# Two in-place weight differences of the down stage moved from VectorE to GpSimd's queue, in an eight-core decoder layer

## The chip, the cores and the metric

The kernel runs on the 8 cores of one Trainium2 chip, the same program on each core with its own tokens, and no core talks to another. Each core has five engines that run side by side and meet at semaphores: TensorE (PE, matmul; its weight loads are listed as PEld), VectorE (DVE), ScalarE (ACT), GpSimd (POOL) and SyncE (SP), and 16 DMA engines. POOL and SP also issue transfers. The metric is the time of the slowest core in microseconds; lower is better. A difference of 2% (some 46 us) is what a verdict goes by.

## The reference, cut to what matters

One decoder layer on 8192 prompt tokens and 1024 sample tokens: two gated token mixers, cross-attention to 256 memory tokens, a squared-ReLU MLP with `h + square(relu(rmsnorm(h) @ w_up)) @ w_down`, and a last RMSNorm. Model width is 2048, MLP width 8192. The change lies in the product with `w_down` alone. A core has 1152 tokens (1024 prompt, 128 sample), held with features on the 128 partitions and tokens along the free dimension.

## The kernel before, in words

The order of work on each engine is written out by hand as lists of units (`pe_order`, `act_order`, `dve_order`). Each unit raises its engine's one counter (`pe_unit`, `act_op`, `dve_op`) by one, and a wait names the unit whose number must have been reached. Each engine runs its list in order, so a unit that waits holds back all behind it.

The MLP runs in four passes `fg` of 2048 hidden features. A pass has an up part, 16 units `("up", fg, j)` of some 7.8 us of matmuls, and then a down part, 8 blocks `m` of 256 output features each. After an up unit VectorE applies the ReLU (`ur`, L1462), ScalarE squares (`us`, L1128), and for every second unit VectorE forms sums and differences of the hidden values (`h1` to `h4`, L1492 to L1502).

A down block is a product of 2x2 blocks done with 7 products in place of 8. The products `("dm", fg, m, i)` (L950, 16 matmuls of 288 columns each) are issued in the order `PRODS = (2, 5, 1, 4, 3, 7, 6)`. The weight slab of a block has four quarters of 1024 columns. VectorE makes from it:

- `wp` (L1472) and `w1` (L1477): three sums of quarters, written into a third buffer, `sum_slot`. Product 2 waits for `w1`.
- `w3` and `w4` (L1484): two differences, written in place into quarters 2 and 3 of the slab. Only products 7 and 6, the last two of the block, read them.
- `d1` to `d7` (L1513, L1517, L1521): the seven products added to or taken from the accumulated output. Product 4 waits for `d2`, product 3 for `d5`, product 7 for `d1`, and the first three products of the next block for `d4`, `d3` and `d7`.

`wbuf` has three slots. Two take slabs in turn (up and down), the third holds the sums. The slab of block m+1 therefore goes where the slab of block m-1 was, and its transfer is issued by GpSimd (L574) once product 6 of block m-1 is done. GpSimd's own queue is a sorted list of such issues, each behind one wait on `pe_unit`; in this stage it holds nothing else. The transfers cast float32 to bf16, 1024 KB each on the SBUF side.

In the last pass TensorE has a short unit `st3` (L962, 18 matmuls of one column) ahead of product 6 of every block but the first, for the last norm's sum of squares.

Of the kernel before, what the change touches and what calls it, by code (L numbers as in the profile page):

```python
# [9 lines left out]
ALU = mybir.AluOpType  # L10
# [19 lines left out]
BLK = 1024  # L30
# [133 lines left out]
def dve_order():  # L164

    o = [("c", i) for i in range(4)] + [("X", k) for k in range(KC)]
    o += [("rc", 0), ("dg", 0), ("dgh",), ("c", 4), ("c", 5), ("rr",)]
    o += [("mn", q) for q in range(4)] + [("mrc",), ("mdg",)]
    o += [("ln", i) for i in range(9)]

    def tiles(*ts):
        return [(n, t) for t in ts for n in (("lg", "lb") if t < 8 else ("lg", "lf", "lb"))]

    def cx(c):
        return [("t1", c), ("t1h", c)], [(n, c) for n in ("p01", "p2", "ps", "ph", "a1", "a1s", "a2", "a2s", "cr")]

    for n in CXBU:
        c = int(n[2])
        if n[:2] == "cx":
            a, b = cx(c)  # L180
            if c == 0:
                o += tiles(0, 1) + a + tiles(2, 3) + b + tiles(4)
            elif c == 1:
                o += a + tiles(5, 6) + b + tiles(7, 8)
            else:
                o += a + b
        else:
            o += [(m, c) for m in ("yb", "z01", "z2", "zr", "zs", "zrs", "ya")]
    for jj in range(8):
        j = 2 * jj  # L190
        o += [("g", j, 0), ("g", j + 1, 0), ("g", j, 1), ("g", j + 1, 1)]
        o += [("Kb", j), ("Ko", j), ("Kb", j + 1), ("Ko", j + 1)]
        o += [("ma", j), ("mc", j), ("mm", j), ("ma", j + 1), ("mc", j + 1), ("mm", j + 1)]
    o += [("r1", k) for k in range(KC)] + [("rc", 1)]
    o += [("qs",)] + [("q", 0, c) for c in range(4)]
    for p in range(4):
        o += [("mx", 0, p), ("nm", 0, p)]
    for h in range(1, 4):
        o += [("smx", h - 1), ("snm", h - 1)]
        if h == 1:  # L200
            o.append(("ri", 0))
        o += [("sri", h - 1), ("spn", h - 1)]
        if h == 1:
            o.append(("pn", 0))
        o += [("q", h, c) for c in range(4)]
        o += [("pvc", h - 1, 1), ("mx", h, 0), ("nm", h, 0), ("pvc", h - 1, 3)]
        for k in range(KC):
            o.append(("xo", h - 1, k))
            if k in (3, 6, 9):
                o += [("mx", h, k // 3), ("nm", h, k // 3)]  # L210
            if k == 11:
                o += [("ri", h), ("pn", h)]
    o += [("smx", 3), ("snm", 3), ("sri", 3), ("spn", 3), ("pvc", 3, 1), ("pvc", 3, 3)]
    for k in range(KC):
        o.append(("xp", k))
        if k % 2 == 0:
            o.append(("xn", 2, k))
    o += [("xsa", 0), ("xsa", 1), ("xns",), ("rc", 2), ("dg", 2)]
    for fg in range(4):
        for c in range(8):  # L220
            if c == 7:
                o += [("wp", fg, 0), ("w1", fg, 0)]
            o.append(("ur", fg, 2 * c))
            if c:
                o += [(n, fg, c - 1) for n in ("h1", "h2", "h3", "h4")]
            o.append(("ur", fg, 2 * c + 1))
        o += [(n, fg, 7) for n in ("h1", "h2", "h3", "h4")]
        for m in range(8):
            o += [(n, fg, m) for n in ("w3", "w4", "d2", "d5", "d1", "d4", "d3")]
            if m < 7:  # L230
                o += [("wp", fg, m + 1), ("w1", fg, m + 1)]
            o += [("d7", fg, m), ("d6", fg, m)]
            if fg == 3 and m:
                o.append(("ss", m - 1))
    o += [("ss", 7), ("rc", 3), ("dg", 3)] + [("y", k) for k in range(KC)]
    return o


def slab_order():
# [62 lines left out]
def build_program():  # L302
# [31 lines left out]
    PE = {n: i + 1 for i, n in enumerate(pe_order())}  # L334
    ACT = {n: i + 1 for i, n in enumerate(act_order())}
    DVE = {n: i + 1 for i, n in enumerate(dve_order())}
    slabs = slab_order()
    slab_at = {s[0]: i for i, s in enumerate(slabs)}

# [32 lines left out]
    with es:  # L372
# [41 lines left out]
        wbuf = sb("wbuf", [P, NB, SLAB], BF16)  # L414
# [52 lines left out]
        def sem(name):  # L467
            return es.enter_context(nc.semaphore(name))

        pe_unit, act_op, dve_op = sem("pe_unit"), sem("act_op"), sem("dve_op")  # L470
        const_in, lnv_in, mem_in = sem("const_in"), sem("lnv_in"), sem("mem_in")
        gn_in, ident_in, wsp_in = sem("gn_in"), sem("ident_in"), sem("wsp_in")
        v_in = [sem("v_in%d" % i) for i in range(4)]
# [74 lines left out]
        @block.gpsimd  # L548
        def _(e):

            for i in range(4):
                if i >= 2:
                    e.wait_ge(dve_op, DVE["X", 3 * i - 5])
                e.dma_start(out=wbuf[:, i // 2, (i % 2) * 2048:(i % 2) * 2048 + 2048],
                            in_=W["w_vx"][i // 2, :, (i % 2) * 2048:(i % 2) * 2048 + 2048]).then_inc(v_in[i], 16)
            e.wait_ge(dve_op, DVE["X", 8])
            loads = []
            for i, (name, w, row, last) in enumerate(slabs):
                if i < 2:
                    continue  # L560
                need = PE[slabs[slab_before(i)][3]] if i >= NB else 0
                loads.append((need, i, "w", i))
            for i, u in enumerate(kv_units):
                need = PE[kv_units[i - NKV]] if i >= NKV else PE["mix", 0]
                loads.append((need, PE[u], u[0], i))
            for need, _, what, i in sorted(loads, key=lambda x: (x[0], x[2] != "w", x[1])):
                if need:
                    e.wait_ge(pe_unit, need)
                if what == "w" and i == NB:
                    e.dma_start(out=WsT, in_=wsp[:, :, :, :]).then_inc(wsp_in, 16)  # L570
                    e.dma_start(out=triu_b, in_=triu[:, :]).then_inc(wsp_in, 16)
                if what == "w":
                    name, w, row, _ = slabs[i]
                    e.dma_start(out=wbuf[:, slab_slot[i], :], in_=W[w][row, :, :]).then_inc(w_in[slab_slot[i]], 16)  # L574
                else:
                    _, h, b = kv_units[i]
                    src = ck if what == "k" else cv
                    if i == 0:
                        e.wait_ge(conv_out, 32)
                    e.dma_start(out=kvr[i % NKV], in_=src[h, b, :, :]).then_inc(kv_in[i % NKV], 16)  # L580

        @block.tensor
        def _(e):
# [32 lines left out]
            for u in pe_order():  # L616
                kind = u[0]
# [281 lines left out]
                elif kind == "dm":  # L899
# [23 lines left out]
                    elif i == 4:  # L923
                        e.wait_ge(dve_op, DVE["d2", fg, m])
                        wt, out, first = raw[:, 8:16, :], pair["b"], False
                        rhs = [M[:, 8 + c, 0:TH] for c in range(8)]
                    elif i == 3:
                        e.wait_ge(dve_op, DVE["d5", fg, m])
                        wt, out, first = raw[:, 0:8, :], pair["c"], False
                        rhs = [M[:, c, TH:TO] for c in range(8)]  # L930
                    elif i == 7:
                        e.wait_ge(dve_op, DVE["d1", fg, m])
                        wt, out, first = raw[:, 16:24, :], pair["a"], False
                        rhs = [HS[:, c, 1, :] for c in range(8)]
                    else:
                        if m:
                            e.wait_ge(dve_op, DVE["d6", fg, m - 1])
                        else:
                            e.wait_ge(act_op, ACT["rbc", 2, 2])
                        wt, out, first = raw[:, 24:32, :], pair["d"], True  # L940
                        rhs = [HS[:, c, 0, :] for c in range(8)]
# [189 lines left out]
        def _(e):  # L1131
            for u in dve_order():
# [331 lines left out]
                elif kind in ("wp", "w1"):  # L1464
# [9 lines left out]
                    else:  # L1474
                        if m:
                            e.wait_ge(pe_unit, PE["dm", fg, m - 1, 1])
                        e.tensor_tensor(out=ws[:, 2 * BLK:3 * BLK], in0=raw[:, 0:BLK], in1=raw[:, BLK:2 * BLK],  # L1477
                                        op=ALU.add).then_inc(dve_op, 1)
                elif kind in ("w3", "w4"):
                    fg, m = u[1], u[2]  # L1480
                    raw = wbuf[:, slab_slot[slab_at["down", fg, m]], :]
                    x, y = (2, 1) if kind == "w3" else (3, 0)
                    e.wait_ge(dve_op, DVE["w1", fg, m])
                    e.tensor_tensor(out=raw[:, x * BLK:(x + 1) * BLK], in0=raw[:, x * BLK:(x + 1) * BLK],  # L1484
                                    in1=raw[:, y * BLK:(y + 1) * BLK], op=ALU.subtract).then_inc(dve_op, 1)
                elif kind in ("h1", "h2", "h3", "h4"):
                    fg, c = u[1], u[2]
                    e.wait_ge(act_op, ACT["us", fg, 2 * c + 1])
# [167 lines left out]
```

## Time and profile before

| | before |
|---|---|
| median of 3 runs | 2285.48 us (2284.09 to 2584.56) |
| the profiled execution's own time | 2284.13 us |
| its span, core 3, the slowest | 2281.9 us |
| spans of the 8 cores | 2268.2 to 2281.9 us |
| granted TensorE clock, the 8 cores | 0.983 to 0.986 |
| TensorE busy | 2173.5 us, 95% |
| VectorE busy | 956.0 us, 42% |
| ScalarE busy | 329.6 us, 14% |
| GpSimd busy | 148.9 us, 7% |
| 16 DMA engines, queue of software-made transfers | 49.0% |

A busy share is an average over all stages. The chain that ended last, followed back from the last instruction, says what set the end; the timeline of a few blocks says by how much each other engine was early. Times of the timeline are microseconds from the span's start; a row gives start, length, engine, line, what is written and read, the number of instructions, and in brackets the idle time before it and what ended it. TensorE's matmuls overlap, so the length of a group of them reaches a little past the start of the next.

### The profile page before, as it was taken

How to read it: one execution, taken by the hardware profiler on the slowest of the kernel's cores; microseconds unless marked ns; L12 is line 12 of the kernel's file. 1: busy time of each engine (PE TensorE's matmuls, PEld its weight loads, DVE VectorE, ACT ScalarE, POOL GpSimd, SP SyncE). 2: the span in 40 equal slices, each digit the busy share in tenths (PEclk: the TensorE clock that was granted, in tenths of full speed). 3: DMA queues.
4: the chain of work that ended last, by engine and by line, in shares of the span. 5: the costliest groups of instructions: out<-in, count | busy, mean ns of one | idle time of the engine just before them, and what ended most of it. 6: DMA issues, size and time to landing. Idle time of an engine off the chain costs nothing.

```text
span 2281.9 us, 37147 instructions; the slowest of 8 cores (2268.2 to 2281.9 us)
## 1 busy us (share of the span) xinstructions
PE 2173.5 (95%) x15758; PEld 1419.4 (62%) x15758; DVE 956.0 (42%) x1061; ACT 329.6 (14%) x488; POOL 148.9 (7%) x284
## 2 busy tenths in 40 slices
PE   4999999999999999989999899999999999999994
PEld 2656666666666666556565566776677667766783
DVE  1273433222222221125336423762277227732676
ACT  2620110101110122111112411001100110011110
POOL 0000000000000000112221000000000000000000
PEclk8999999999999999999999999999999999999997
DMA  8645555454454595589999343443344433434444
GB/s 202 145 86 95 91 102 92 86 92 80 81 91 77 92 227 117 90 130 159 150 152 152 52 75 71 69 84 58 72 75 75 74 64 69 83 65 75 75 75 166
DMA packets 51280, 226.17 MB, mean 99 GB/s; under 512 B 6192, under 2 KB 8624, under 8 KB 32304
## 3 DMA queue, kind: packets, MB, share of 16 engines
q0 software_dynamic: 40320, 189.06, 49.0%
q1 hardware_dynamic: 10800, 34.75, 4.6%
q8 instruction: 128, 2.10, 0.4%
q14 instruction: 32, 0.26, 0.0%
HBM read 400.63 MB, written 12.20 MB: 181 GB/s over the span
## 4 chain that ended last, share of the span: by engine, by line
PE 87%; DMA 6%; DVE 3%; issue 2%; ACT 1%; POOL 0%; DVEq 0%; SPq 0%; ACTq 0%; POOLq 0%
PE PS L605 60%; PE PS L950 18%; DMA Z<-xT 2%; PE PS L637 2%; DMA wbuf<-w_mix 1%; DMA UW<-cv 1%; PE PS L720 1%; PE PS L708 1%; PE PS L869 1%; DMA rbc<-ck 1%; DVE BIG L1533 1%; PE PS L758 1%; PE PS L781 1%; DMA rbc<-cv 1%; PE PS L626 1%
## 5 line engine op out<-in xcount | busy, mean ns | idle before, releaser
L605 PE MATMUL PS<-BIG,wbuf 128*128 128x384 bf16 (+1 forms) x3840 | 635.4, 327 | 1.2 <-ACT UW L1079 1.2
L605 PE MATMUL PS<-Z,wbuf 128*128 128x384 bf16 x3648 | 602.5, 328 | 0.0
L605 PEld LDWEIGHTS PS<-BIG,wbuf 128*128 128x128 bf16 x3840 | 375.7, 98 | 253.7 <-issue 3.2
L605 PEld LDWEIGHTS PS<-Z,wbuf 128*128 128x128 bf16 x3648 | 356.8, 98 | 236.5 <-issue 5.8
L950 PE MATMUL PS<-M,wbuf 128*128 128x288 bf16 x2048 | 261.3, 286 | 7.9 <-DVE BIG L1513 7.5
L950 PEld LDWEIGHTS PS<-M,wbuf 128*128 128x128 bf16 x2048 | 200.0, 98 | 59.9 <-issue 9.3
L605 PE MATMUL PS<-M,wbuf 128*128 128x384 bf16 x1344 | 228.5, 326 | 4.9 <-DVE BIG L1381 1.9
L1462 DVE SCALAR_TENSOR_TENSOR UW<-PS,rbc 128x1152 f32<-128x1152 f32 x64 | 86.9, 1357 | 323.0 <-PE PS L605 314.0
L950 PE MATMUL PS<-UW,wbuf 128*128 128x288 bf16 x1536 | 199.8, 286 | 0.0
L1128 ACT ACTIVATE M<-UW 128x1152 bf16<-128x1152 f32 x64 | 74.4, 1163 | 755.2 <-DVE UW L1462 755.2
L605 PEld LDWEIGHTS PS<-M,wbuf 128*128 128x128 bf16 x1344 | 127.3, 97 | 86.1 <-issue 6.8
L950 PEld LDWEIGHTS PS<-UW,wbuf 128*128 128x128 bf16 x1536 | 149.7, 98 | 37.5
L1381 DVE TENSOR_TENSOR BIG<-PS,BIG 128x1152 f32<-128x1152 f32 x64 | 86.6, 1357 | 142.8 <-PE PS L605 141.6
L1340 DVE TENSOR_TENSOR Z<-PS,rbc 128x1152 f32<-128x1152 f32 x32 | 43.4, 1358 | 197.8 <-PE PS L605 197.8
L1517 DVE TENSOR_TENSOR BIG<-PS,BIG 128x1152 f32<-128x1152 f32 x64 | 86.9, 1358 | 53.0 <-PE PS L950 52.6
L1513 DVE TENSOR_TENSOR BIG<-BIG,PS 128x1152 f32<-128x1152 f32 x64 | 86.7, 1354 | 13.9 <-PE PS L950 9.9
L1521 DVE TENSOR_TENSOR BIG<-PS,BIG 128x576 f32<-128x576 f32 x96 | 72.8, 758 | 33.4 <-PE PS L950 27.4
L1084 ACT ACTIVATE Z<-Z 128x1152 f32<-128x1152 f32 x32 | 37.2, 1163 | 340.7 <-DVE Z L1340 340.6
L1348 DVE TENSOR_TENSOR Z<-PS,Z 128x1152 f32<-128x1152 f32 x32 | 43.4, 1358 | 76.1 <-PE PS L605 76.1
L626 PE MATMUL PS<-wbuf,BIG 128*128 128x512 bf16 x112 | 35.0, 465 | 30.0 <-DVE BIG L1155 16.2
L1395 DVE CAST M<-PS 128x1152 bf16<-128x1152 f32 x12 | 16.3, 1358 | 94.9 <-PE PS L605 94.9
L990 ACT ACTIVATE UW<-BIG 128x1152 bf16<-128x1152 f32 (+1 forms) x32 | 35.5, 1110 | 121.5 <-DVE BIG L1381 112.2
(185 smaller groups left out, 1325.9 us busy)
## 6 DMA issues: line engine op xcount, KB each, us to landing
wbuf<-w_up POOLq DMA_DIRECT2D x32, 1024.0 KB, 8.5
wbuf<-w_down POOLq DMA_DIRECT2D x32, 1024.0 KB, 9.1
UW<-ck POOLq DMA_DIRECT2D x45, 256.0 KB, 10.1
UW<-cv POOLq DMA_DIRECT2D x45, 256.0 KB, 9.3
Z<-xT SPq DMA_DIRECT2D x16, 577.0 KB, 10.2
BIG<-xT SPq DMA_DIRECT2D x16, 576.0 KB, 34.7
y<-BIG SPq DMA_DIRECT2D x16, 576.0 KB, 4.9
wbuf<-w_cx POOLq DMA_DIRECT2D x8, 1024.0 KB, 9.5
```

The source lines that it names most:

```text
L605: m = e.matmul(a[:, t, 0:w], lhsT=wb[:, k0 + k, col:col + P], rhs=src[:, k0 + k, t * NW:t * NW + w], start=(k == 0), stop=(k == nk - 1))
L626: e.matmul(vb_of(0, ti), lhsT=X[:, k, ti * P:(ti + 1) * P], rhs=wb[:, k, :], start=(k == 0), stop=(k == KC - 1))
L637: m = e.matmul(vb_of(s, ti)[:, 0:n], lhsT=X[:, k, ti * P:(ti + 1) * P], rhs=wb[:, k, :], start=(k == 0), stop=(k == KC - 1))
L950: mm = e.matmul(out[:, hf, :], lhsT=wt[:, c, :], rhs=rhs[c][:, hf * TQ:(hf + 1) * TQ], start=(first and c == 0), stop=(c == 7), skip_group ...
L1128: e.activation(out=H[:, h_of(j), :], in_=tu, func=AF.Square).then_inc(act_op, 1)
L1340: e.tensor_tensor(out=t3(G[:, q, :]), in0=acc_of(src)[:, :, 0:NW], in1=t3(rbc[:, 0:TO]), op=ALU.mult).then_inc(dve_op, 1)
L1348: e.tensor_tensor(out=t3(G[:, q, :]), in0=acc_of(src)[:, :, 0:NW], in1=t3(G[:, q, :]), op=ALU.mult).then_inc(dve_op, 1)
L1381: e.tensor_tensor(out=t3(R[:, k, :]), in0=acc_of(src)[:, :, 0:NW], in1=t3(R[:, k, :]), op=ALU.add).then_inc(dve_op, 1)
L1462: e.scalar_tensor_tensor(out=t3(tu), in0=acc_of(("up", fg, j))[:, :, 0:NW], scalar=0.0, in1=t3(rbc[:, 0:TO]), op0=ALU.max, op1=ALU.mult).t ...
L1513: e.tensor_tensor(out=diag, in0=diag, in1=twice(pair["b" if i == 2 else "c"]), op=ALU.subtract).then_inc(dve_op, 1)
L1517: e.tensor_tensor(out=o, in0=twice(pair["b" if i == 4 else "c"]), in1=o, op=ALU.add).then_inc(dve_op, 1)
L1521: e.tensor_tensor(out=o, in0=pair["d" if i == 6 else "a"], in1=o, op=ALU.add).then_inc(dve_op, 1)
```

## The change

A list `pool_order` with the units `w3` and `w4` of all 32 blocks and a counter `pool_op` are added. VectorE's list loses these 64 units. GpSimd gets them in its sorted queue of transfers: for block m behind `dm(m-1, 1)` (for m = 0 behind `up 13`), which is a place, not a wait; what each waits for is `w1` of its own block on VectorE. Products 7 and 6 wait for `w3` and `w4` on `pool_op`.

```diff
         for m in range(8):
-            o += [(n, fg, m) for n in ("w3", "w4", "d2", "d5", "d1", "d4", "d3")]
+            o += [(n, fg, m) for n in ("d2", "d5", "d1", "d4", "d3")]
...
+def pool_order():
+
+    return [(n, fg, m) for fg in range(4) for m in range(8) for n in ("w3", "w4")]
...
+            for n, fg, m in pool_order():
+                need = PE["dm", fg, m - 1, 1] if m else PE["up", fg, 13]
+                loads.append((need, slab_at["down", fg, m], n, (fg, m)))
             for need, _, what, i in sorted(loads, key=lambda x: (x[0], x[2] != "w", x[1])):
+                if what in ("w3", "w4"):
+                    fg, m = i
+                    raw = wbuf[:, slab_slot[slab_at["down", fg, m]], :]
+                    x, y = (2, 1) if what == "w3" else (3, 0)
+                    e.wait_ge(dve_op, DVE["w1", fg, m])
+                    e.tensor_tensor(out=raw[:, x * BLK:(x + 1) * BLK], in0=raw[:, x * BLK:(x + 1) * BLK],
+                                    in1=raw[:, y * BLK:(y + 1) * BLK], op=ALU.subtract).then_inc(pool_op, 1)
+                    continue
...
                         e.wait_ge(dve_op, DVE["d1", fg, m])
+                        e.wait_ge(pool_op, POOL["w3", fg, m])
...
+                        e.wait_ge(pool_op, POOL["w4", fg, m])
...
-                elif kind in ("w3", "w4"):
-                    fg, m = u[1], u[2]
-                    raw = wbuf[:, slab_slot[slab_at["down", fg, m]], :]
-                    x, y = (2, 1) if kind == "w3" else (3, 0)
-                    e.wait_ge(dve_op, DVE["w1", fg, m])
-                    e.tensor_tensor(out=raw[:, x * BLK:(x + 1) * BLK], in0=raw[:, x * BLK:(x + 1) * BLK],
-                                    in1=raw[:, y * BLK:(y + 1) * BLK], op=ALU.subtract).then_inc(dve_op, 1)
```

GpSimd's queue from the last up slabs of the first pass on, before. L574 is the issue of a slab's transfer, L580 that of keys and values of the attention stage.

```order
L580 DMA UW<-cv 128x1024 [waits pe_unit] x5
L580 DMA rbc<-cv 128x1024 [waits pe_unit] x2
L574 DMA wbuf<-w_up 128x4096 [waits pe_unit] x7
L574 DMA wbuf<-w_down 128x4096 [waits pe_unit] x8
L574 DMA wbuf<-w_up 128x4096 [waits pe_unit] x8
```

The same place in the changed kernel, where L592 is the issue of a slab and L582 the pair `w3`, `w4`.

```order
L592 DMA wbuf<-w_up 128x4096 [waits pe_unit] x7
L592 DMA wbuf<-w_down 128x4096 [waits pe_unit]
L582 TENSOR_TENSOR wbuf<-wbuf 128x1024 [waits dve_op] x2
L592 DMA wbuf<-w_down 128x4096 [waits pe_unit]
L582 TENSOR_TENSOR wbuf<-wbuf 128x1024 [waits dve_op] x2
L592 DMA wbuf<-w_down 128x4096 [waits pe_unit]
L582 TENSOR_TENSOR wbuf<-wbuf 128x1024 [waits dve_op] x2
```

Between the issue of slab m and that of slab m+1 there now stands the pair of block m, which waits for VectorE's `w1` of block m.

VectorE's queue at the turn from the up part to the down part, before: `h1` to `h4`, the pair (L1484), `d2` and `d5` (L1513), then the block's other additions and the next block's sums.

```order
L1492 TENSOR_TENSOR UW<-M 128x1152 [waits act_op]
L1495 TENSOR_TENSOR UW<-M 128x576 [waits act_op]
L1499 TENSOR_TENSOR M<-M 128x576 [waits act_op,dve_op]
L1502 TENSOR_TENSOR M<-M 128x576 [waits act_op]
L1484 TENSOR_TENSOR wbuf<-wbuf 128x1024 [waits dve_op] x2
L1513 TENSOR_TENSOR BIG<-BIG,PS 128x2x576 [waits pe_unit,dve_op] x2
L1521 TENSOR_TENSOR BIG<-PS,BIG 128x576 [waits pe_unit,dve_op]
L1517 TENSOR_TENSOR BIG<-PS,BIG 128x2x576 [waits pe_unit,dve_op] x2
L1472 TENSOR_TENSOR wbuf<-wbuf 128x2048 [waits w_in1,pe_unit]
L1477 TENSOR_TENSOR wbuf<-wbuf 128x1024 [waits pe_unit]
```

The same place in the changed kernel.

```order
L1505 TENSOR_TENSOR UW<-M 128x1152 [waits act_op]
L1508 TENSOR_TENSOR UW<-M 128x576 [waits act_op]
L1512 TENSOR_TENSOR M<-M 128x576 [waits act_op,dve_op]
L1515 TENSOR_TENSOR M<-M 128x576 [waits act_op]
L1526 TENSOR_TENSOR BIG<-BIG,PS 128x2x576 [waits pe_unit,dve_op] x2
L1534 TENSOR_TENSOR BIG<-PS,BIG 128x576 [waits pe_unit,dve_op]
L1530 TENSOR_TENSOR BIG<-PS,BIG 128x2x576 [waits pe_unit,dve_op] x2
L1492 TENSOR_TENSOR wbuf<-wbuf 128x2048 [waits w_in1,pe_unit]
L1497 TENSOR_TENSOR wbuf<-wbuf 128x1024 [waits pe_unit]
```

`d2` and `d5` now follow the hidden sums at once; nothing else changed places on VectorE.

## Rows read from the trace of the kernel before

**Rows 1.** The page: busy time, share and instructions of each engine.

```profile
PE 2173.5 (95%) x15758; PEld 1419.4 (62%) x15758; DVE 956.0 (42%) x1061; ACT 329.6 (14%) x488; POOL 148.9 (7%) x284
```

**Rows 2.** Chain that ended last (start, length, what): third and fourth pass.

```profile
1664.73 104.04 PE PS L950 x848
...
2157.70 0.43 PE PS L962 x18
2158.13 13.74 PE PS L950 x112
```

**Rows 3.** TensorE's waits, whole span: total, times, longest.

```profile
PE PS L950 <- DVE BIG L1513: 7.5, 4, 1.9
```

**Rows 4.** Timeline, core 3, third pass: block 0 of the down part begins.

```profile
1651.13 1.22 DVE L1472 TENSOR_TENSOR wbuf<-wbuf 128x2048 bf16<-128x2048 bf16 x1 [8.23 <-DMA wbuf<-w_down]
1652.27 0.68 DVE L1477 TENSOR_TENSOR wbuf<-wbuf 128x1024 bf16<-128x1024 bf16 x1
...
1654.14 0.75 DVE L1492 TENSOR_TENSOR UW<-M 128x1152 bf16<-128x1152 bf16 x1
...
1657.15 1.36 DVE L1462 SCALAR_TENSOR_TENSOR UW<-PS,rbc 128x1152 f32<-128x1152 f32 x1 [0.95 <-PE PS L605]
1657.51 0.53 POOL L574 DMA_DIRECT2D wbuf<-w_down  x1 [15.07 <-PE PS L605]
...
1661.84 1.29 DVE L1484 TENSOR_TENSOR wbuf<-wbuf 128x1024 bf16<-128x1024 bf16 x2
1663.23 2.81 DVE L1513 TENSOR_TENSOR BIG<-BIG,PS 128x1152 f32<-128x1152 f32 x2
...
1664.73 4.08 PE L950 MATMUL PS<-M,wbuf 128*128 128x288 bf16 x32 [1.88 <-DVE BIG L1513]
```

**Rows 5.** Timeline, core 3, third pass: block 1 into block 2.

```profile
1673.28 0.53 POOL L574 DMA_DIRECT2D wbuf<-w_down  x1 [15.23 <-PE PS L950]
...
1682.71 1.36 DVE L1517 TENSOR_TENSOR BIG<-PS,BIG 128x1152 f32<-128x1152 f32 x1 [0.60 <-PE PS L950]
1683.98 1.22 DVE L1472 TENSOR_TENSOR wbuf<-wbuf 128x2048 bf16<-128x2048 bf16 x1
1685.12 0.68 DVE L1477 TENSOR_TENSOR wbuf<-wbuf 128x1024 bf16<-128x1024 bf16 x1
...
1686.29 4.08 PE L950 MATMUL PS<-M,wbuf 128*128 128x288 bf16 x32
1687.00 0.53 POOL L574 DMA_DIRECT2D wbuf<-w_down  x1 [13.19 <-PE PS L950]
```

**Rows 6.** All transfers of `w_down`, core 3: issues, and issue to landing.

```profile
L574 POOL DMA_DIRECT2D wbuf<-w_down x32: 527/527/537, 1404.7 to 2217.3; - x32
DMA to landing us min/median/max: 8.0/9.1/11.4
```

**Rows 7.** Transfers, down stage: core 3's up slabs; core 2's down slabs.

```profile
wbuf<-w_up POOLq DMA_DIRECT2D x24, 1024.0 KB, 8.6
...
wbuf<-w_down POOLq DMA_DIRECT2D x31, 1024.0 KB, 9.9
```

**Rows 8.** Timelines of GpSimd and VectorE at the kernel's start.

```profile
1.55 1.20 POOL L554 DMA_DIRECT2D wbuf<-w_vx  x2 [0.85 <-POOLq L303]
14.93 0.82 DVE L1155 TENSOR_SCALAR BIG<-Z,gn 128x1154 bf16<-128x1154 f32 x1 [6.63 <-DMA Z<-xT]
16.29 0.53 POOL L554 DMA_DIRECT2D wbuf<-w_vx  x1 [13.55 <-DVE BIG L1155]
```

**Rows 9.** Groups by line: busy, mean ns of one, idle before.

```profile
L1462 DVE SCALAR_TENSOR_TENSOR UW<-PS,rbc 128x1152 f32<-128x1152 f32 x64 | 86.9, 1357 | 323.0 <-PE PS L605 314.0
L1128 ACT ACTIVATE M<-UW 128x1152 bf16<-128x1152 f32 x64 | 74.4, 1163 | 755.2 <-DVE UW L1462 755.2
```

**Rows 10.** Windows: stretch, length, busy by engine, granted clock, DMA share, GB/s.

```profile
1010.00:1018.00 8.00, 0.82 (x21) 0.73 (x22) 1.30 (x1) 0.00 (x0) 1.06 (x2) 0.81 1.02 145
1673.00:1700.00 27.00, 27.00 (x222) 21.57 (x221) 20.88 (x22) 0.00 (x0) 1.06 (x2) 1.00 0.47 79
```

More of the change, by code:

```diff
@@ L336, in build_program @@
     DVE = {n: i + 1 for i, n in enumerate(dve_order())}
+    POOL = {n: i + 1 for i, n in enumerate(pool_order())}
     slabs = slab_order()
@@ L470, in build_program @@
         pe_unit, act_op, dve_op = sem("pe_unit"), sem("act_op"), sem("dve_op")
+        pool_op = sem("pool_op")
         const_in, lnv_in, mem_in = sem("const_in"), sem("lnv_in"), sem("mem_in")
```

## The prediction, made before the changed kernel ran

> **What bounds the kernel now.** I read the page's busy shares first, then the chain that ended last, then TensorE's waits, and then two short timelines of the down part. TensorE is busy 95% of the span, VectorE 42%, GpSimd 7% [rows 1]. By shares VectorE is no bound anywhere and GpSimd is nearly idle, so the move looks free; the shares cannot say more. The chain shows the down part as one unbroken stretch of matmuls, 104 us of L950 from block 0's product 4 to the end of the pass [rows 2]. Before that stretch stand four stalls, one per pass, 7.5 us in all, 1.9 us the longest, put down to `d2` (L1513) [rows 3]. So VectorE is waited for once per pass, and nowhere else in the down part. The timeline of that place shows why: the chain is hidden sums, then the pair `w3`, `w4` (1661.84, 1.29 us for both), then `d2` (1663.23), then product 4 (1664.73) [rows 4]. In the blocks after it a slab is issued every 13.72 us (1673.28, 1687.00), which is the length of a block's seven products [rows 5].
>
> The number that matters is the slack of the weights. A slab is issued at 1673.28 and `wp` reads it at 1683.98, right behind `d3` (1682.71 + 1.36), so VectorE and not the transfer sets that start [rows 5]. `w1` ends at 1685.12 + 0.68 = 1685.80, and TensorE, which needs it for product 2, starts at 1686.29 [rows 5]. A start of TensorE comes 0.15 us after its releaser ends (`d2` ends at 1663.23 + 1.35 = 1664.58, the matmul starts at 1664.73) [rows 4]. So `w1` is only 0.34 us early in every block. The slab's landing takes 9.1 us in the median, 8.0 to 11.4 [rows 6]: it is there at about 1682.4, 1.6 us early.
>
> **What the change removes.** 64 operations of 0.68 us leave VectorE. They were on the path in block 0 of each pass only. There `d2` can start when `h4` ends, 1.31 us sooner (the pair's slot from about 1661.92 to 1663.23) [rows 4]. Product 1 ends around 1662.9, so product 4 gains all of it: **4 x 1.31 = 5.2 us faster**. In the other 28 blocks TensorE does not wait for VectorE, and the removed work is worth nothing there.
>
> **What it adds.** GpSimd now runs slab m's issue, then waits for `w1`(m), then the pair, and only then issues slab m+1. Before, that issue depended on nothing but product 6 of block m-1. This closes a loop through three engines:
>
> `w1`(m) ends -> GpSimd starts `w3` -> `w3`, `w4` -> issue of slab m+1 -> landing -> `wp`(m+1), `w1`(m+1) -> `w1`(m+1) ends.
>
> If the loop is longer than a block of matmuls, TensorE waits the difference at product 2 of every block. Its terms:
>
> - Hand-off from VectorE to GpSimd: 0.54 us. At the kernel's start an operation ends at 14.93 + 0.82 = 15.75 and GpSimd starts at 16.29 [rows 8]. Below it, a start 0.1 us after the release is possible for an operation that is no transfer.
> - The pair on GpSimd. No row shows GpSimd computing, so I bound it. The low end is the same operation on VectorE, 0.68 us [rows 4]. For the high end I suppose an engine that fetches its two inputs one after the other, at one element per step of the slower engines. ScalarE takes 1163 ns for 1152 elements, VectorE 1357 ns on float32 [rows 9]; over 1024 elements that is 1.03 and 1.21 us, twice that 2.07 and 2.41. I take **2.24 us each**, 4.48 for the pair. It is nearer to the high end because 0.68 us is VectorE's fast rate for bf16, which neither ScalarE's row nor VectorE's float32 row reaches. Upper end 2.41.
> - From the pair to the issue: two transfers back to back start 0.6 us apart (1.20 us for two) with 0.53 busy, so the queue itself adds under 0.1; after a wait it adds 0.54 [rows 8]. I take 0.3, ends 0.1 and 0.54.
> - Landing 9.1 us [rows 6]; ends 8.6, the median of the up slabs, and 9.9, core 2's median [rows 7].
> - Start of `wp` after the landing 0.1; `wp` and `w1` together 1685.80 - 1683.98 = 1.82 [rows 5].
>
> Sum: 0.54 + 4.48 + 0.3 + 9.1 + 0.1 + 1.82 = **16.34 us against 13.72**, 2.62 us too long. The Trainium skill (GPSIMD Engine Reference, section Performance versus the Vector engine) gives about 2.6 cycles per element at 1.2 GHz for a two-input operation, which for 1024 elements would be 2.2 us, by which the sum would come out 1 to 2 us lower than mine; by the 0.68 us of VectorE's row it would be a gain. No row here shows it.
>
> **Where the loop bites.** Block 0's pair starts at 1652.95 + 0.54 and is done at about 1658.0, so slab 1 is issued near 1658.3 in place of 1657.51 [rows 4]. It lands near 1667.4, while `wp`(1) is due at about 1669, so block 1 is not late. From block 2 on each slab is late: the first link loses 2.62 - 0.34 = 2.28 us, the links of blocks 3 to 7 lose 2.62 each, 15.4 us per pass. Four passes: 61.5. In the last pass a block lasts 0.43 us longer through the statistics unit (13.74 + 0.43) [rows 2], so its six links lose 2.7 us less: 58.8. The first up slab of the next pass is also issued behind a pair: 0.54 + 4.48 + 0.3 + 8.6 = 13.9 us after `w1`(7), about when block 7 ends. I cost that at nothing; its cover is the block's length of 13.72, and it would be three times some tenths. Products 7 and 6 wait for the pair, but the pair ends 5 us after `w1`, and product 7 starts five products (9.8 us) after `w1`: hidden.
>
> Behind `wp`, which now waits for the landing, stand `w1`, `d7` and `d6` on VectorE. `d7` is wanted by product 1, 4 us after product 2, so this is no second wait.
>
> **Sum: 58.8 - 5.2 = 53.6 us slower.** The profiled execution's own time was 2284.13 us, 1.35 below the median of the runs: 2284.13 + 53.6 = **2338 us**. With the low ends (2.07, hand-offs 0.54 and 0.1, landing 8.6) the loop is 15.3, the result 2314; with the high ends (2.41, 0.54, 0.54, 9.9) it is 17.7, the result 2371. Core 2, whose span was 2271 us but whose landings take 0.8 us more, would come to about 2346 by the same sum, so it may become the slowest core.
>
> **Rivals.**
>
> *GpSimd is fast enough (other side).* The loop closes inside the block if the pair takes less than 13.72 - 11.86 = 1.86 us, 0.93 us each: then TensorE never waits at product 2, and the 5.2 us of block 0 are all that is left: 2279 us. For it: the same operation takes 0.68 us on VectorE [rows 4]. Against it: the two rates of rows 9, which give 1.03 us even for one pass. Up to about 1.1 us each the loss stays below the gain. Chance 0.09. A middle case, 1.1 to 1.8 us each, gives 2283 to 2316 by the same sum: chance 0.12.
>
> *GpSimd and VectorE shut each other out.* While both read two inputs from SBUF, one might stand still until the other's operation ends. In block 1 and later GpSimd's pair runs beside additions that take one input from PSUM, so nothing happens. In block 0 it runs from 1653.5 to 1658.0, exactly over the hidden sums that start at 1654.14 [rows 4]. If they wait for all of it, they start 3.8 us late and end near 1660.1; the last ReLU, at 1657.15 before, then starts 2.95 us late, and with it `d2` and product 4. Four passes: 11.8 us on top, 2350 us. No row here has GpSimd reading, so it is open. The Trainium skill (SBUF — State Buffer, section Who interferes with whom) states it as an exclusive lock between a VectorE instruction with two SBUF inputs and a GpSimd instruction that reads SBUF. Chance 0.2, with the loop as forecast.
>
> *The stalls lower TensorE's clock.* After a stretch with 0.8 us of matmuls in 8 the granted clock was 0.81, but after the 1.88 us stall the next 27 us had 1.00 [rows 10]. Stalls of 2.6 us are near the second. If it fell to 0.81 over the stage's 460 us, over 100 us would be added. Chance 0.02.
>
> *The landings lengthen or shorten.* Core 3's own run from 8.0 to 11.4 us [rows 6]. Each 0.5 us is 12 us of the result over 24 links. This is part of the range, not a case of its own.
>
> **How the numbers follow.** The forecast (loop too long, sums undisturbed) has 0.57 with 2314 to 2371; the shut-out case 0.2 with 2326 to 2383; the middle case 0.12; the fast GpSimd 0.09; the clock 0.02. The predicted time is 2338. A range of 2300 to 2375 leaves out the fast GpSimd, part of the middle case and the tops of the others, some 0.19. Within 2% means up to 2331.2 here, about what a measurement of this kernel tells from no change. The pair at 2.1 us each and a landing of 9.1 stand just at that line, so of the forecast's 0.57 I give 0.17 to within 2%, of the shut-out case 0.02, and all of the fast and middle cases but 0.01: 0.39 within 2%. Slower by over 2%: 0.6. Faster by over 2% needs 46 us where the only stall to gain is 7.5: the 0.01 that is left.
>
> **What would show it.** GpSimd's row for the pair near 2.2 us each; the issues of `w_down` behind it, 5 to 6 us after `w1` ends; `wp` idle on the transfer in blocks 2 to 7, 24 times; TensorE waiting for L1497 some 2.5 us, 24 times, 60 us in all; the distance of two issues 16 us and not 13.7; the wait for `d2` down from 1.9 to 0.6 us. If the hidden sums of the last pair show gaps in VectorE while GpSimd computes, it is the shut-out. The forecast is wrong if GpSimd takes under 1 us, or if landings fall well below 8.6 us.

## The result and the profile after

The changed kernel takes 2302.05 us in the median of 5 runs (2297.56 to 2370.74) against 2284.67 us of the kernel before (2283.79 to 2584.56, 5 runs). The ratio is 1.0074 with a 95% interval of 1.0052 to 1.0096: slower by 0.7%, some 17 us, and not by the 2.3% that was forecast. Ratios here and below leave out executions in which the cores of one die ran longer at a lower clock, so a median over all runs of a kernel can lie further off. The profiled execution is the run of 2302.05 us; its slowest core is core 1.

The page of the changed kernel, header, busy shares and two groups of section 5, answers [rows 1]:

```profile
span 2300.2 us, 37211 instructions; the slowest of 8 cores (2289.2 to 2300.2 us)
PE 2178.8 (95%) x15758; PEld 1418.2 (62%) x15758; DVE 930.9 (40%) x997; ACT 328.9 (14%) x488; POOL 285.7 (12%) x348
L970 PE MATMUL PS<-M,wbuf 128*128 128x288 bf16 x2048 | 261.9, 286 | 17.9 <-DVE wbuf L1497 11.3
L582 POOL TENSOR_TENSOR wbuf<-wbuf 128x1024 bf16<-128x1024 bf16 x64 | 136.5, 2148 | 330.4 <-DVE wbuf L1497 330.4
```

GpSimd's busy time grew by 136.8 us and VectorE's fell by 25. The waits of the stage (total, times, longest) answer [rows 3]:

```profile
DVE wbuf L1492 <- DMA wbuf<-w_down: 48.9, 25, 7.6
PE PS L970 <- DVE wbuf L1497: 11.3, 20, 1.3
PE PS L970 <- DVE BIG L1526: 3.2, 4, 0.8
PE PS L970 <- DVE UW L1482: 3.2, 4, 0.9
```

`L1492` is `wp`, `L1497` `w1`, `L1526` `d2` and `d5`, `L1482` the ReLU. The four stalls behind `d2` (7.5 us before) are down to 3.2, but four new ones behind the last ReLU (L1482) cost another 3.2. On top stand 20 waits for `w1`, 11.3 us: the forecast wait at product 2, at a fifth of its size.

The timelines of [rows 4, 5] and of this part lie in the second of the four passes (1656.8 us is where its down part begins), not in the third, as the headings of those rows and of the first chain row in [rows 2] say; nothing in the sums depends on it.

The chain of the changed kernel runs through the loop itself. Core 1, second pass, start, length and what, one turn:

```profile
1698.02 8.04 DMA wbuf<-w_down
...
1706.22 0.06 DVE wbuf L1492
...
1707.36 0.70 DVE wbuf L1497
...
1708.20 0.09 POOL wbuf L582
1708.30 2.00 issue
1710.30 2.07 POOL wbuf L582
1712.37 8.09 DMA wbuf<-w_down
```

A slab is issued at 1698.02 and the next at 1712.37: 14.35 us, against 13.72 in [rows 5]. The terms are landing 8.04, to the start of `wp` 0.16, `wp` and `w1` 1.83, hand-off to GpSimd 0.15, the pair up to the next issue 4.17.

On core 1 the waits of TensorE in the stage sum to 17.7 us against 7.5, so 10.2 more. Measured from the first to the last product of each pass, its four down parts take 464.7 us against 449.9, 14.8 more. The difference fits a restart that costs a little more than its wait: block 2 lasts 14.34 us, 0.62 over 13.72, with 0.46 of it shown as a wait. Up to the end of the last matmul, the mean over the eight cores is 465.6 us against 451.4, 14.2 more. What is left of the difference lies ahead of the first down part, where both kernels are the same: it begins 4.5 us later on core 1 and 1.3 us later on core 3. I take that for scatter between executions.

### The profile page after: what moved, and what is told of

The parts are those of the page before. It is cut to its first block, busy times and chain, and to the rows that moved or that the text cites. A ratio compares the mean times of both kernels' runs of the same rounds, so it can differ in the third digit from the quotient of the medians.

```text
span 2300.2 us, 37211 instructions; the slowest of 8 cores (2289.2 to 2300.2 us)
## 1 busy us (share of the span) xinstructions
PE 2178.8 (95%) x15758; PEld 1418.2 (62%) x15758; DVE 930.9 (40%) x997; ACT 328.9 (14%) x488; POOL 285.7 (12%) x348
## 4 chain that ended last, share of the span: by engine, by line
PE 73%; DMA 14%; issue 5%; DVE 5%; POOL 2%; ACT 1%; DVEq 0%; SPq 0%; POOLq 0%; ACTq 0%
PE PS L623 57%; DMA wbuf<-w_down 8%; PE PS L970 6%; DMA Z<-xT 2%; POOL wbuf L582 2%; PE PS L655 2%; DMA wbuf<-w_mix 1%; PE PS L738 1%; PE PS L726 1%; PE PS L887 1%; DMA UW<-cv 1%; PE PS L776 1%; DVE wbuf L1497 1%; DVE BIG L1546 1%; PE PS L799 1%
## 5 line engine op out<-in xcount | busy, mean ns | idle before, releaser
L970 PE MATMUL PS<-M,wbuf 128*128 128x288 bf16 x2048 | 261.9, 286 | 17.9 <-DVE wbuf L1497 11.3
L1482 DVE SCALAR_TENSOR_TENSOR UW<-PS,rbc 128x1152 f32<-128x1152 f32 x64 | 86.9, 1357 | 317.4 <-PE PS L623 308.3
L582 POOL TENSOR_TENSOR wbuf<-wbuf 128x1024 bf16<-128x1024 bf16 x64 | 136.5, 2148 | 330.4 <-DVE wbuf L1497 330.4
L1526 DVE TENSOR_TENSOR BIG<-BIG,PS 128x1152 f32<-128x1152 f32 x64 | 86.7, 1355 | 41.0 <-PE PS L970 40.2
L592 POOL DMA_DIRECT2D wbuf<-w_up x32 | 17.0, 532 | 422.4 <-PE PS L623 370.0
## 6 DMA issues: line engine op xcount, KB each, us to landing
Z<-xT SPq DMA_DIRECT2D x16, 577.0 KB, 10.6
```

Of the source, the lines that this page charges most:

```text
L970: mm = e.matmul(out[:, hf, :], lhsT=wt[:, c, :], rhs=rhs[c][:, hf * TQ:(hf + 1) * TQ], start=(first and c == 0), stop=(c == 7), skip_group ...
L1482: e.scalar_tensor_tensor(out=t3(tu), in0=acc_of(("up", fg, j))[:, :, 0:NW], scalar=0.0, in1=t3(rbc[:, 0:TO]), op0=ALU.max, op1=ALU.mult).t ...
L1526: e.tensor_tensor(out=diag, in0=diag, in1=twice(pair["b" if i == 2 else "c"]), op=ALU.subtract).then_inc(dve_op, 1)
```

## The experiments

The theory after the first result: the loop is there, each block pays its length over 13.72 us, and block 0 pays because GpSimd and VectorE hold each other up. The rivals are that GpSimd's work hurts wherever it stands, and that the cost is not per block. All numbers of a ratio are against the kernel before on the same chip.

### The issue ahead of the pair

```diff
-                need = PE["dm", fg, m - 1, 1] if m else PE["up", fg, 13]
+                need = PE["dm", fg, m - 1, 6] if m else PE["up", fg, 13]
```

> Edit: from block 1 on the pair stands in GpSimd's queue behind the issue of the next slab, not ahead of it; block 0 is unchanged. Loop theory (each slab's issue waits for the pair, the pair for w1, w1 for the slab before): the loop is cut, slabs are issued every 13.72 us again, TensorE's waits for w1 (11.3 us in 20 waits in the changed kernel) go to under 2 us, and the time falls from about 2302 to 2283 to 2286. The stalls in block 0 (3.2 us behind the last ReLU and 3.2 us behind d2, all passes) stay, as the pair still runs beside the hidden sums. Rival (GpSimd's pair hurts in itself, by slowing VectorE or the transfers whenever it runs): the time stays at 2297 to 2305, with VectorE operations stretched in blocks 1 to 7. On landings: if cores that share a memory collide only while their phases stand still, stretches with landings of 9.4 to 10 us come back beside stretches of 8.1.

Measured: ratio 1.0001 (0.9992 to 1.0010), median 2286.88 against 2287.43. GpSimd and `wp` in the second pass, timeline of core 2:

```profile
1687.42 0.57 POOL L592 DMA_DIRECT2D wbuf<-w_down  x1 [8.96 <-DVE BIG L1534]
1688.02 4.21 POOL L582 TENSOR_TENSOR wbuf<-wbuf 128x1024 bf16<-128x1024 bf16 x2
1698.12 1.22 DVE L1492 TENSOR_TENSOR wbuf<-wbuf 128x2048 bf16<-128x2048 bf16 x1
...
1701.14 0.57 POOL L592 DMA_DIRECT2D wbuf<-w_down  x1 [8.91 <-DVE BIG L1534]
```

The issues are 13.72 us apart again and TensorE has no wait for `w1` left. (The brackets name a VectorE line as releaser; by the kernel the issue waits for `pe_unit` alone, and stands 0.71 us behind the start of the block's product 2, as in [rows 5].) The same 64 operations on GpSimd cost nothing when the issue stands ahead of them. The loss was the place in the queue, and the rival falls. The waits in block 0 are still there (3.2 behind `d2`, 2.9 behind the last ReLU).

### Block 0's pair behind the hidden sums

```diff
-                need = PE["dm", fg, m - 1, 1] if m else PE["up", fg, 13]
+                need = PE["dm", fg, m - 1, 6] if m else PE["up", fg, 15]
...
-                    e.wait_ge(dve_op, DVE["w1", fg, m])
+                    e.wait_ge(dve_op, DVE["w1", fg, m] if m else DVE["h4", fg, 7])
```

> Edit: as the run before it, and in block 0 the pair waits for the last hidden sum h4 and stands behind the issue of slab 1. Shut-out theory (a two-input VectorE operation and GpSimd's pair exclude each other, so the hidden sums of channel group 6 took 1.71 and 2.37 us in place of 0.75 and 0.45): the sums are back at 0.75 and 0.45, the last ReLU is no longer waited for, and product 4 starts 1.3 us sooner than in the kernel before, in all four passes: wait for d2 about 0.55 us each, 5 us less than before in total, 2279 to 2281. Rival (the sums were stretched by something else, or moving the pair makes product 7 of block 0 wait): same as the run before it, 2283 to 2286, or a new wait of product 7 on GpSimd.

Measured: ratio 0.9987 (0.9975 to 0.9998), some 3 us faster. First the changed kernel at the turn to the down part, timeline of core 1, to be set beside [rows 4]:

```profile
1659.71 4.72 POOL L582 TENSOR_TENSOR wbuf<-wbuf 128x1024 bf16<-128x1024 bf16 x2 [9.71 <-DVE wbuf L1497]
1660.74 1.71 DVE L1505 TENSOR_TENSOR UW<-M 128x1152 bf16<-128x1152 bf16 x1
...
1662.37 2.37 DVE L1508 TENSOR_TENSOR UW<-M 128x576 bf16<-128x576 bf16 x1
```

`h1` took 0.75 us in [rows 4] and takes 1.71 here, `h2` took 0.45 in the same timeline and takes 2.37; the second GpSimd operation is stretched too, 4.72 us for the two where later pairs take 4.20. In the run with the late pair the same two, in the second pass of its slowest core, core 6:

```profile
1655.64 0.75 DVE L1505 TENSOR_TENSOR UW<-M 128x1152 bf16<-128x1152 bf16 x1
...
1656.31 0.45 DVE L1508 TENSOR_TENSOR UW<-M 128x576 bf16<-128x576 bf16 x1
...
1664.59 2.81 DVE L1526 TENSOR_TENSOR BIG<-BIG,PS 128x1152 f32<-128x1152 f32 x2
1664.64 4.21 POOL L582 TENSOR_TENSOR wbuf<-wbuf 128x1024 bf16<-128x1024 bf16 x2 [4.03 <-DVE M L1515]
```

The sums are back at 0.75 and 0.45. `d2` and `d5` (L1526), which take one input from PSUM, run beside the pair at their usual 2.81 us for two, and the pair at its usual 4.21. So the two engines held each other up while both took two inputs from SBUF, and not where VectorE took one of them from PSUM. The Trainium skill states this (SBUF — State Buffer, section Who interferes with whom): a VectorE instruction with two SBUF inputs contends with a GpSimd instruction that reads SBUF, and one with at most one such input, outside the 2-port modes, does not. The trace agrees with both: 0.75 against 1.71 us, and 2.81 us for two in either kernel. TensorE's waits in the stage are 2.7 us in all. The ratio alone does not tell the gain from the 5 us expected, as its interval reaches from 0.5 to 5.7 us; in the traces the down parts take 446.2 us in the mean of the eight cores against 451.4, which is 5.2 us less, the gain forecast for block 0.

### No pair at all

Left out: `w3` and `w4`.

```diff
-            for n, fg, m in pool_order():
+            for n, fg, m in []:
...
-                        e.wait_ge(pool_op, POOL["w3", fg, m])
...
-                        e.wait_ge(pool_op, POOL["w4", fg, m])
```

> Left out: w3 and w4 are computed nowhere (products 7 and 6 read the raw quarters). This is the most that taking the pair off VectorE can give: 5 us by block 0 alone (product 4's wait 1.9 to 0.55 us), 2279 to 2280, the same as the late pair of block 0. If it is well below 2278, VectorE's pair cost more than the four stalls show. On landings: if the late first packets of the kernel before (2.6 us after the issue in place of 1.2, landing 9.5 in place of 8.1) came from VectorE's pair, which starts 0.4 us behind each issue, they are gone here; if they come from the core that shares the memory, stretches of them are still there, in the up part too.

Measured: ratio 0.9985 (0.9976 to 0.9994), 3.4 us, and 446.3 us for the down parts in the mean of the eight cores. The waits of TensorE are the same 2.7 us behind `d2` as in the run before it. This is all that the removal of the pair from VectorE is worth with this order of work, and the late pair gets it.

### A third operation in the loop, whole and half

```diff
-    return [(n, fg, m) for fg in range(4) for m in range(8) for n in ("w3", "w4")]
+    return [(n, fg, m) for fg in range(4) for m in range(8) for n in ("w3", "w4", "w5")]
...
+                    if what == "w5":
+                        e.wait_ge(pool_op, POOL["w4", fg, m])
```

`w5` repeats `w3` as added work, over 1024 columns here, so quarter 2 has quarter 1 taken off twice; products 7 and 6 wait for it.

> Edit: the changed kernel with a third GpSimd operation of the same size per block, behind the pair and ahead of the next issue (it takes quarter 1 from quarter 2 a second time). Loop theory: the loop grows by the operation, 2.1 us, and the wait between it and the one before, 0.1 to 0.3: issues 16.6 us apart in place of 14.4, TensorE waits 2.2 us more in each of 24 blocks: 50 to 56 us over the changed kernel, 2350 to 2358; landings stay near 8.1. Rival (slack somewhere in the loop, or the cost is not per block): under 25 us more, below 2327.

Measured: ratio 1.0415 (1.0383 to 1.0447), 95 us over the kernel before, far over the 66 to 73 expected. The waits for `w1` are 63.0 us in 24 times, 51.7 over the changed kernel: the slope that the loop gives. The rest is in two other places. The hidden sums are held through three operations, and the wait behind the last ReLU grew from 3.2 to 10.6 us. And TensorE ran slower after its stalls: timeline and windows (length, busy by engine, granted clock, DMA share, GB/s) of core 2:

```profile
1731.21 5.75 PE L972 MATMUL PS<-M,wbuf 128*128 128x288 bf16 x32 [3.20 <-DVE wbuf L1499]
...
1713.00:1730.00 17.00, 15.01 (x123) 11.74 (x121) 9.21 (x10) 0.00 (x0) 6.84 (x4) 1.00 0.34 63
1731.00:1736.00 5.00, 4.79 (x26) 3.32 (x27) 2.34 (x3) 0.00 (x0) 4.68 (x3) 0.66 0.00 0
```

32 matmuls that take 4.08 us take 5.75 behind a stall of 3.20 us. The granted clock over those 5 us is 0.66, part of them at the lower level of 1.2 GHz. TensorE's busy time is 2205.4 us against 2178.8, 27 us more. So 52 + 7 + 27 = 86 us, and the spans of the two traces, 2387.9 and 2300.2 us, lie 87.7 apart. The ratios (1.0415 less 1.0074) say 78: this one rests on two executions, of 2373.88 and 2389.48 us, and the trace is of the longer.

The half-size operation:

```diff
+                    w = BLK // 2 if what == "w5" else BLK
```

> Edit: the changed kernel with a third GpSimd operation of 512 columns per block ahead of the issue, half the size of the one before (part of quarter 2 has quarter 1 taken off twice). The loop grows by 1.06 + 0.2 us to 15.6. TensorE's stalls are then near 2 us, the length that did not lower its clock in the kernel before, so this is the clean slope: 24 x 1.26 = 30 us, and up to 4 more for hidden sums held longer in block 0: 1.3 to 1.6% over the changed kernel, 2.0 to 2.4% over the kernel before. If the whole-size run lost 95 us because stalls of 3 us lowered the clock, no stretch of the down stage is below 1.00 here. If the loop's price itself is steeper than its length, this run is over 3%.

Measured: ratio 1.0216 (1.0158 to 1.0273), inside the 2.0 to 2.4% expected. Waits for `w1` 42.7 us in 24 times, where 11.3 + 30 = 41.3 were due. In the second pass of core 2 the issues are 15.7 to 16.2 us apart (15.6 expected). One part missed: the clock did fall behind some stalls. Core 2, timeline and windows:

```profile
1721.00 4.08 PE L973 MATMUL PS<-M,wbuf 128*128 128x288 bf16 x32 [2.00 <-DVE wbuf L1500]
...
1737.23 5.75 PE L973 MATMUL PS<-M,wbuf 128*128 128x288 bf16 x32 [2.35 <-DVE wbuf L1500]
...
1720.00:1737.00 17.00, 13.88 (x112) 10.89 (x112) 10.27 (x11) 0.00 (x0) 5.88 (x4) 1.00 0.34 64
1737.00:1742.00 5.00, 4.77 (x26) 3.30 (x27) 2.32 (x3) 0.00 (x0) 4.67 (x3) 0.66 0.00 0
```

Behind 2.00 us the clock stayed at 1.00 here, behind 2.35 it was 0.66. The length of the stall alone does not decide it. The first row below is from the run with the whole-size operation, the second from the kernel before, both core 2, third pass:

```profile
2009.53 4.08 PE L972 MATMUL PS<-M,wbuf 128*128 128x288 bf16 x32 [3.14 <-DVE wbuf L1499]
...
1886.85 5.75 PE L950 MATMUL PS<-M,wbuf 128*128 128x288 bf16 x32 [2.00 <-DVE BIG L1513]
```

There 3.14 us left the 32 matmuls at 4.08 us, and 2.00 us were followed by 5.75. Over the down parts of all cores of the two runs with a third operation, slower matmuls stand behind none of 204 stalls under 1.9 us, behind 27 of 81 from 1.9 to 2.4 us, and behind 77 of 136 from 2.4 to 3.3 us. What else decides is open. In the changed kernel no stall was followed by a lower clock; the longest was 1.3 us on its slowest core and 2.3 us on core 2.

### The pair cut to 8 columns

Left out: all but 8 columns of `w3` and `w4`.

```diff
-                    e.tensor_tensor(out=raw[:, x * BLK:(x + 1) * BLK], in0=raw[:, x * BLK:(x + 1) * BLK],
-                                    in1=raw[:, y * BLK:(y + 1) * BLK], op=ALU.subtract).then_inc(pool_op, 1)
+                    e.tensor_tensor(out=raw[:, x * BLK:x * BLK + 8], in0=raw[:, x * BLK:x * BLK + 8],
+                                    in1=raw[:, y * BLK:y * BLK + 8], op=ALU.subtract).then_inc(pool_op, 1)
```

> Left out: the pair covers 8 of 1024 columns, so nearly all of w3 and w4 is not computed; place and waits are those of the changed kernel. Loop theory: it is the pair's length that costs and not its place. The loop is 0.15 + 0.2 to 0.5 + 8.1 to 9.5 + 0.1 + 1.82, 10.4 to 12.1 us, inside the block of 13.72: no wait for w1, issues 13.72 us apart, no stretched hidden sums, the same time as the kernel without a pair, 0.1 to 0.2% under the kernel before. With issues on a fixed beat the late first packets (2.5 us after the issue) should be back in whole stretches of some cores. Rival (the wait of GpSimd's queue on VectorE itself is the cost): near the changed kernel, 0.5% or more over the kernel before.

Measured: two executions, 2278.24 us (the profiled one) and 2279.83, too few for an interval, where 13 of the 23 runs of the kernel before on that chip lie at 2282 to 2287 and none below. There is no wait for `w1`, and TensorE waits 2.7 us behind `d2` as without a pair. The down parts take 446.2 us in the mean of the eight cores, as with the late pair. The queue's wait on VectorE costs nothing; the length of the work behind it does.

### One operation ahead of the issue, one behind

```diff
                 need = PE["dm", fg, m - 1, 1] if m else PE["up", fg, 13]
+                if m and n == "w4":
+                    need = PE["dm", fg, m - 1, 6]
```

> Edit: from block 1 on only w3 stands ahead of the next slab's issue and w4 behind it; block 0 as in the changed kernel. The loop is 0.15 + 2.1 + 8.1 + 0.1 + 1.82 = 12.3 us, under 13.72, and with a late landing of 9.5 us 13.7, just at it: no stalls for w1 or tenths, the time of the run with the issue first, 0.0 to 0.1% over the kernel before. Rival (any GpSimd work ahead of the issue costs in proportion): half the changed kernel's loss, 0.35%.

Measured: ratio 0.9987 (0.9963 to 1.0010), no wait for `w1`. Half of the work ahead of the issue costs nothing, not half of the loss: the price starts where the loop passes the block, as the theory has it.

### `d2` ahead of the last sums, with the pair on GpSimd and on VectorE

With the pair on GpSimd, late in block 0 and behind the issue elsewhere:

```diff
-        o += [(n, fg, 7) for n in ("h1", "h2", "h3", "h4")]
+        o += [("d2", fg, 0)] + [(n, fg, 7) for n in ("h1", "h2", "h3", "h4")]
...
-            o += [(n, fg, m) for n in ("d2", "d5", "d1", "d4", "d3")]
+            o += [(n, fg, m) for n in ("d2", "d5", "d1", "d4", "d3") if m or n != "d2"]
```

> Edit: as the run with the late pair of block 0 (issue first, block 0's pair behind h4), and on VectorE d2 of block 0 stands ahead of the last four hidden sums, in the 1.36 us in which VectorE waits for ScalarE's last square. If the 0.68 us that product 4 still waits behind d2 is the last stall of the down stage, it goes and no other takes its place (h4 ends about 0.4 us later, before the eighth chunk of product 4 wants it): 2.7 us below that run, 2279 to 2281 where the kernel before is at 2287. Rival: the sums, now later, hold product 1 or product 4 at their last chunk, and the time stays.

Measured: ratio 0.9955 (0.9931 to 0.9978), median 2277.06 against 2285.06. That is 8 to 10 us faster than the kernel before, and the lowest ratio of this study. The down parts take 442.8 us in the mean of the eight cores, 8.6 less than before. Timeline of core 3, second pass:

```profile
1656.41 1.36 DVE L1526 TENSOR_TENSOR BIG<-BIG,PS 128x1152 f32<-128x1152 f32 x1 [0.60 <-PE PS L970]
1657.68 0.75 DVE L1505 TENSOR_TENSOR UW<-M 128x1152 bf16<-128x1152 bf16 x1
...
1659.99 4.08 PE L970 MATMUL PS<-M,wbuf 128*128 128x288 bf16 x32
```

`d2` runs in VectorE's gap, and product 4 has no idle time in front of it: no stall is left between the up part and the last norm. Then the same order on the kernel before, the pair staying on VectorE behind `d5`:

```diff
-            o += [(n, fg, m) for n in ("w3", "w4", "d2", "d5", "d1", "d4", "d3")]
+            o += [(n, fg, m) for n in (("w3", "w4", "d2", "d5", "d1", "d4", "d3") if m else
+                                       ("d5", "w3", "w4", "d1", "d4", "d3"))]
```

with `d2` of block 0 ahead of the sums as above.

> Edit: the kernel before (pair on VectorE, GpSimd's queue untouched), with VectorE's order changed in block 0 of each pass alone: d2 ahead of the last four hidden sums, the pair behind d5. If all that the move could ever give were the four stalls behind d2, and GpSimd is not needed for them, the stalls are gone here too (7.5 us of waits for L1513 to none) and the time is that of the best version so far, 0.3 to 0.5% under the kernel before, 2276 to 2279. Rival (VectorE needs the relief in blocks 1 to 7 too, or the pair behind d5 now holds d1 and product 7): less than half of it, over 2281.

Measured: ratio 0.9964 (0.9948 to 0.9979), medians 2280.90 and 2288.45. The waits for `d2` are gone here too; a wait of 0.17 us per pass appears at the start of block 1. The two intervals overlap, so the ratios do not resolve what GpSimd adds to this order. In the traces the down parts take 444.3 us in the mean of the eight cores: 7.1 of the 8.6 us come from the order on VectorE, and 1.5 from the move.

## Why the prediction was wrong

The mechanism was right, with its place: GpSimd's queue closes a loop, TensorE waits for `w1` at product 2, nothing hides it. The forecast of 2338 us lies 36 us too high, and the measured ratio is 0.7% where over 2% was given 0.6. The measured median lies at the very end of the range (2300 to 2375), and the change is a third of the one forecast. The forecast's two ends also come out a little off by its own sum: 2313 and 2370 in place of 2314 and 2371.

**The sum of the loop is the step that failed.** 16.34 us were forecast, 14.35 measured, and the excess over 13.72 is 0.63 in place of 2.62. By terms:

| term | forecast | measured, the turn shown |
|---|---|---|
| VectorE to GpSimd | 0.54 | 0.15 |
| the pair | 4.48 | 4.20 |
| pair to issue | 0.3 | none (the issue starts some 0.03 us before the pair's last row ends) |
| landing | 9.1 | 8.04 |
| to `wp`, and `wp` with `w1` | 1.92 | 1.99 |

Of the four that were open, the hand-off and the pair came out near their low ends (0.1 and 4.14), the other two under theirs. 24 links of the missing 1.99 us are 48 us. The turn shown is a quick one. Over the 24 turns of core 1 the landing is 8.19 us in the mean (7.99 to 8.92) and the loop 14.51, and the forecast's own formula gives 24 x 0.79 - 4 x 0.34 - 2.7 = 14.9 us. The 24 blocks from one product 2 to the next last 15.3 us longer than TensorE's own work; 11.3 us of it are shown as waits, and most of the rest is a restart of 0.16 us behind each. So the formula held, and its terms were wrong. In a sum that is a small difference of two large ones (16.3 - 13.7), an error of 12% in the first changes the result fourfold; the low end of the forecast, 2314, still held the landing at 8.6 and the first hand-off at 0.54.

**The hand-off** was read from a transfer's start [rows 8]. That 0.54 us belongs to starting a transfer after a wait, not to waking GpSimd: an operation there starts 0.15 us behind its releaser. Nor does a transfer pay it when it stands right behind GpSimd's own work.

**The pair** at 2.12 us each was bounded well by the two engine rates of [rows 9]. The Trainium skill's figure (GPSIMD Engine Reference, section Performance versus the Vector engine, about 2.6 cycles per element) would be 2.2 us, an estimate; the trace nearly agrees, with 2.12 us, or 2.5 cycles per element at the same 1.2 GHz.

**The landing** was the largest term that missed. I took a median over 32 transfers of core 3, whose spread was shown [rows 6]. It was a mixture of two kinds. In the kernel before, the landings of core 3 late in the second pass, and of core 2 in the third:

```profile
DMA to landing us min/median/max: 9.5/9.8/9.9
...
DMA to landing us min/median/max: 8.9/10.7/11.4
```

Core 2's slabs over all passes in the changed kernel (count, KB, median to landing), where [rows 7] has 9.9:

```profile
wbuf<-w_down POOLq DMA_DIRECT2D x31, 1024.0 KB, 8.1
```

In the packet records a transfer's first packet comes mostly 1.2 to 1.4 us behind the issue, or 1.9 to 2.8 us, and it is mostly one or the other for a whole stretch of blocks. Counted over the 256 slabs of the down parts on all cores, the first packet comes later than 1.9 us in 78 cases in the kernel before. With the pair absent it is 110, with the issue first 86, late pair 31, 8 columns 70, one and one 62, and 91 and 102 in the last two. In the three kernels whose loop is longer than the block it is 7, 19 and 20. So a core whose issues keep a fixed beat can stay in the bad kind for a whole pass, and where it waits for its own landing that hardly happens. VectorE's pair, which starts 0.4 us behind each issue before, is not the cause, as the run without a pair has the most. Nor is it anything in the order of work, which is the same on all cores: in the kernel before, cores 1, 5 and 7 have not one such case. That two cores that share a path meet while their beats stand still is my reading; the records of different cores have no common clock here, so it is argued, not shown.

**Block 0.** The gain of 5.2 us did not come: the shut-out, a rival with a chance of 0.2, was real. Its price was smaller than its worst case. The hidden sums were held 2.9 us together and the last ReLU started 0.9 us late, not 2.95; TensorE then waited 0.8 us at product 5, a wait that the rival had not named, and 0.8 at product 4. Together 6.4 us against 7.5 before. Without the pair there the waits are 2.7 us, so the shut-out cost 3.7 us of waits, and not 11.8. The 0.6 us forecast to be left at product 4 were 0.68 once the pair was out of the way, and with it the gain of 5.2 us came.

**The rest.** That products 7 and 6 never wait for the pair held. So did the up slabs at no cost: TensorE has no wait for `w_up` in the changed kernel. That core 2 might become the slowest did not hold in the profiled execution: the cores' spans differ by 11.0 us (13.7 before), and core 2's is 2291.4. In one of the other four, of 2306.82 us, it was the slowest.

**The clock.** It did not fall in the changed kernel. The rival spoke of 0.81 over the whole stage, over 100 us; no run shows that. (The 27 us at 1.00 in [rows 10] begin 8 us behind the 1.88 us stall; the 5 us right behind it had 1.00 too.) But it left out a smaller case, which stood once in the trace it was made from: core 2 of the kernel before, 5.75 us for 32 matmuls behind a stall of 2.00 us. In the two runs with a third operation the lower clock followed 77 of 136 stalls from 2.4 to 3.3 us and cost some 1.7 us each time (5.75 less 4.08). For 24 stalls of 2.6 us, as forecast, that makes an estimate of 23 us more, which the sum put at nothing.

## What to carry to other kernels

Work put ahead of a transfer's issue in an in-order queue joins the chain of that transfer, however idle its engine is; put it behind the issue, where it ran here for nothing. If the verdict hangs on a loop's length against a beat, measure every hand-off on the same kind of instruction, and split a landing time by stretches before taking a median. Ask whether the stalls that a move should remove can be had by order alone: here `d2` in a gap of VectorE, with the pair left where it was, took 7.1 us off the down parts, and the move to GpSimd at its best place 5.2.

## What the runs showed of the hardware

- A GpSimd subtraction of 128x1024 bf16 takes 2.12 us, against 0.68 on VectorE, and a pair 4.20.
- An operation on GpSimd starts 0.15 us behind its releaser on VectorE, a transfer on GpSimd's queue 0.54 us [rows 8], and 0 us behind work of its own.
- With both engines on two SBUF inputs (core 1 of the changed kernel), a VectorE operation of 0.45 us took 2.37, and the GpSimd operation up to 2.63 in place of 2.12.
- Behind some stalls of 2 to 3 us the granted clock was 0.66 over the next 5 us, and behind others of the same length 1.00: 3.14 us left it, 2.00 us lowered it once. Behind none of 204 stalls under 1.9 us did it fall.
- The first packet of a 1024 KB transfer came mostly 1.2 to 1.4 or 1.9 to 2.8 us behind its issue, mostly the same for a whole stretch of equal beats; where the beat followed the landing it was later than 1.9 us in 7 to 20 of 256 cases, elsewhere in 31 to 110.
